# RG-LRU gates as tanh of the half argument, and another order of the recurrent pipeline's steps

## The diff under test

The two sigmoid gates become tanh of half the argument, with halved biases, since sigmoid(z) = (1 + tanh(z/2)) / 2. The affine part goes into what reads them: the exponentials get halved constants as both scale and bias, and the products with i and xc become (i + 1) * a2 and 0.5 * a2 * xc. The steps are then issued in a fixed list in place of the turn-by-turn one.

```diff
-    for (col, mul) in ((SC_CM8, -8.0), (SC_C16, -16.0), (SC_C8, 8.0)):
+    for (col, mul) in ((SC_CM8, -4.0), (SC_C16, -8.0), (SC_C8, 4.0)):
...
+    SC_HBA, SC_HBI = 64, 72
+    A('dve', lambda e: e.tensor_scalar(out=sc[:, SC_HBA:SC_HBA + 8], in0=cp[:, CP_BA:CP_BA + 8], scalar1=0.5,
+                                       scalar2=None, op0=ALU.mult), reads=['cp'], writes=['sc_hba'])
...
-                A('act', lambda e: e.activation(out=dst[:, t2 * 512:(t2 + 1) * 512], in_=PS[pb][:], func=AF.Sigmoid,
-                                                bias=cp[:, bcol + m:bcol + m + 1]),
+                A('act', lambda e: e.activation(out=dst[:, t2 * 512:(t2 + 1) * 512], in_=PS[pb][:], func=AF.Tanh,
+                                                bias=sc[:, bcol + m:bcol + m + 1], scale=0.5),
...
-        steps.append(lambda: A('act', lambda e: e.activation(out=a2[:], in_=rr[:], func=AF.Exp,
-                                                             scale=sc[:, SC_C16 + m:SC_C16 + m + 1]),
+            return lambda: A('act', lambda e: e.activation(out=out[:], in_=rr[:], func=func, scale=ap_, bias=ap_),
...
+        st['a2'] = expo(a2, AF.Exp, SC_C16)
+        st['T'] = expo(tt_, AF.Tanh, SC_C8)
+        st['a'] = expo(rr, AF.Exp, SC_CM8)
...
-        steps.append(lambda: A('dve', lambda e: e.tensor_tensor(out=a2[:], in0=a2[:], in1=ii[:], op=ALU.mult),
+        st['u1'] = lambda: A('dve', lambda e: e.scalar_tensor_tensor(out=a2[:], in0=ii[:], scalar=1.0, in1=a2[:],
+                                                                     op0=ALU.add, op1=ALU.mult),
...
-        steps.append(lambda: A('dve', lambda e: e.tensor_tensor(out=a2[:], in0=a2[:], in1=xc[:], op=ALU.mult),
+        st['u2'] = lambda: A('dve', lambda e: e.scalar_tensor_tensor(out=a2[:], in0=a2[:], scalar=0.5, in1=xc[:],
+                                                                     op0=ALU.mult, op1=ALU.mult),
...
+    ORDER = [('F', 'proj0'), ('F', 'proj1'), ('B', 'a2'), ('F', 'conv0'), ('B', 'T'), ('F', 'conv1'), ('B', 'a'),
+             ('B', 'om'), ('F', 'conv2'), ('B', 'sqrt'), ('F', 'conv3'), ('F', 'xcb'), ('B', 'u1'), ('B', 'u2'),
+             ('B', 'yr0'), ('F', 'g_rr0'), ('B', 'yr1'), ('F', 'g_rr1'), ('F', 'g_ii0'), ('F', 'g_ii1'),
+             ('B', 'scan'), ('B', 'mult')]
     units = [(m, hf) for m in range(8) for hf in range(2)]
-    for (m, hf) in units:
-        fr = rec_front(m, hf)
-        for i_ in range(max(len(fr), len(prev_back))):
-            if i_ < len(fr):
-                fr[i_]()
-            if i_ < len(prev_back):
-                prev_back[i_]()
+    for (m, hf) in units + [(None, None)]:
+        fr = rec_front(m, hf) if m is not None else None
+        for (w_, nm) in ORDER:
+            d_ = fr if w_ == 'F' else prev_back
+            if d_ is not None:
+                d_[nm]()
```

More of the change, by code:

```diff
@@ L246, in build_nc @@
     bp = alloc("bp", [128, BP_W], BF16)
-    sc = alloc("sc", [128, 64], F32)
+    sc = alloc("sc", [128, 96], F32)
     lng = alloc("lng", [128, D], F32)
@@ L322, in build_nc @@
     CKEYS = ['sc_c%d' % c for c in (SC_CM8, SC_C16, SC_C8)]
+    SC_HBA, SC_HBI = 64, 72
+    A('dve', lambda e: e.tensor_scalar(out=sc[:, SC_HBA:SC_HBA + 8], in0=cp[:, CP_BA:CP_BA + 8], scalar1=0.5,
+                                       scalar2=None, op0=ALU.mult), reads=['cp'], writes=['sc_hba'])
+    A('dve', lambda e: e.tensor_scalar(out=sc[:, SC_HBI:SC_HBI + 8], in0=cp[:, CP_BI:CP_BI + 8], scalar1=0.5,
+                                       scalar2=None, op0=ALU.mult), reads=['cp'], writes=['sc_hbi'])
     ring_i = [0]
@@ L605, in rec_front @@
         xc, xcb = T['xc'], T['xcb']
-        steps = []
+        st = {}
         def proj(t2):
@@ L625, in proj, with gate @@
             return f
[L626 to L629, removed]
+        st['proj0'], st['proj1'] = proj(0), proj(1)
+        st['conv0'] = lambda: A('dve', lambda e: e.tensor_scalar(out=xc[:], in0=xp[:, b0:b0 + HT], scalar1=cw[:, 3:4],
+                                                                 scalar2=cb, op0=ALU.mult, op1=ALU.add),
+                                reads=xrk + ['cp'], writes=[('xc', u)])
         for j in range(3):
-            steps.append(lambda j=j: A('dve', lambda e: e.scalar_tensor_tensor(
+            st['conv%d' % (j + 1)] = lambda j=j: A('dve', lambda e: e.scalar_tensor_tensor(
                 out=xc[:], in0=xp[:, b0 - 3 + j:b0 - 3 + j + HT], scalar=cw[:, j:j + 1], in1=xc[:],
-                op0=ALU.mult, op1=ALU.add), reads=xrk + ['cp', ('xc', u)], writes=[('xc', u)]))
-        steps.append(lambda: A('act', lambda e: e.copy(out=xcb[:], in_=xc[:]), reads=[('xc', u)], writes=[('xcb', u)]))
-        def gate(wbd, dst, bcol, kname, t2):
+                op0=ALU.mult, op1=ALU.add), reads=xrk + ['cp', ('xc', u)], writes=[('xc', u)])
+        st['xcb'] = lambda: A('act', lambda e: e.copy(out=xcb[:], in_=xc[:]), reads=[('xc', u)], writes=[('xcb', u)])
+        def gate(wbd, dst, bcol, bkey, kname, t2):
             def f():
@@ L641, in f @@
                   reads=[('xcb', u), 'bp'], writes=[psk(pb)])
-                A('act', lambda e: e.activation(out=dst[:, t2 * 512:(t2 + 1) * 512], in_=PS[pb][:], func=AF.Sigmoid,
-                                                bias=cp[:, bcol + m:bcol + m + 1]),
-                  reads=[psk(pb), 'cp'], writes=[(kname, u, t2)])
-            return f
-        for (wbd, dst, bcol, kname) in ((wa_bd, T['rr'], CP_BA, 'rr'), (wi_bd, T['ii'], CP_BI, 'ii')):
+                A('act', lambda e: e.activation(out=dst[:, t2 * 512:(t2 + 1) * 512], in_=PS[pb][:], func=AF.Tanh,
+                                                bias=sc[:, bcol + m:bcol + m + 1], scale=0.5),
+                  reads=[psk(pb), bkey], writes=[(kname, u, t2)])
+            return f
+        for (wbd, dst, bcol, bkey, kname) in ((wa_bd, T['rr'], SC_HBA, 'sc_hba', 'rr'),
+                                              (wi_bd, T['ii'], SC_HBI, 'sc_hbi', 'ii')):
             for t2 in range(2):
-                steps.append(gate(wbd, dst, bcol, kname, t2))
-        return steps
+                st['g_%s%d' % (kname, t2)] = gate(wbd, dst, bcol, bkey, kname, t2)
+        return st
     def rec_back(m, hf):
@@ L671, in rec_back @@
-        steps.append(lambda: A('act', lambda e: e.activation(out=a2[:], in_=a2[:], func=AF.Sqrt),
-                               reads=[('a2', u)], writes=[('a2', u)]))
-        steps.append(lambda: A('dve', lambda e: e.tensor_tensor(out=a2[:], in0=a2[:], in1=ii[:], op=ALU.mult),
-                               reads=[('a2', u)] + ik_all, writes=[('a2', u)]))
-        steps.append(lambda: A('dve', lambda e: e.tensor_tensor(out=a2[:], in0=a2[:], in1=xc[:], op=ALU.mult),
-                               reads=[('a2', u), ('xc', u)], writes=[('a2', u)]))
+        st = {}
@@ new lines, in expo @@
+        def expo(out, func, col):
+            ap_ = sc[:, col + m:col + m + 1]
+            return lambda: A('act', lambda e: e.activation(out=out[:], in_=rr[:], func=func, scale=ap_, bias=ap_),
+                             reads=rk_all + CKEYS, writes=[('a2', u)] if out is a2 else (tk_all if out is tt_ else rk_all))
+        st['a2'] = expo(a2, AF.Exp, SC_C16)
+        st['T'] = expo(tt_, AF.Tanh, SC_C8)
+        st['a'] = expo(rr, AF.Exp, SC_CM8)
+        st['om'] = lambda: A('dve', lambda e: e.scalar_tensor_tensor(out=a2[:], in0=a2[:], scalar=1.0, in1=tt_[:],
+                                                                     op0=ALU.add, op1=ALU.mult),
+                             reads=[('a2', u)] + tk_all, writes=[('a2', u)])
@@ new lines, in rec_back @@
+        st['sqrt'] = lambda: A('act', lambda e: e.activation(out=a2[:], in_=a2[:], func=AF.Sqrt),
+                               reads=[('a2', u)], writes=[('a2', u)])
+        st['u1'] = lambda: A('dve', lambda e: e.scalar_tensor_tensor(out=a2[:], in0=ii[:], scalar=1.0, in1=a2[:],
+                                                                     op0=ALU.add, op1=ALU.mult),
+                             reads=[('a2', u)] + ik_all, writes=[('a2', u)])
+        st['u2'] = lambda: A('dve', lambda e: e.scalar_tensor_tensor(out=a2[:], in0=a2[:], scalar=0.5, in1=xc[:],
+                                                                     op0=ALU.mult, op1=ALU.mult),
+                             reads=[('a2', u), ('xc', u)], writes=[('a2', u)])
@@ L685, in scan @@
                   writes=['hcar'])
-        steps.append(scan)
+        st['scan'] = scan
         def yr(t2):
@@ L703, in yr @@
             return f
-        steps += [yr(0), yr(1)]
-        steps.append(lambda: A('dve', lambda e: e.tensor_tensor(out=recT[:, m, hf * HT:(hf + 1) * HT], in0=ii[:],
+        st['yr0'], st['yr1'] = yr(0), yr(1)
+        st['mult'] = lambda: A('dve', lambda e: e.tensor_tensor(out=recT[:, m, hf * HT:(hf + 1) * HT], in0=ii[:],
                                                                 in1=tt_[:], op=ALU.mult),
```

(25 more changed lines are left out.)

## What the kernel has to compute

```python
xc = causal_depthwise_conv(xr, conv_w, conv_b)          # 4 taps
xb = xc.reshape(B, S, 16, 64)
r = sigmoid(einsum('bsni,nij->bsnj', xb, w_a) + b_a)
i = sigmoid(einsum('bsni,nij->bsnj', xb, w_i) + b_i)
log_a = -8.0 * r * softplus(-lru_lambda)
a = exp(log_a)
u = sqrt(-expm1(2.0 * log_a)) * (i * xc)
h[t] = a[t] * h[t-1] + u[t]                             # associative scan
rec_out = h * gelu(yr)
```

## The kernel as it stood

| what | before |
|---|---|
| time, median of 2 runs | 2105.38 us (2064.01 to 2146.75) |
| profiled execution: time | 2046.09 us |
| profiled execution: span of the core shown | 2044.6 us |
| PE busy | 1461.5 us (71%) |
| ACT busy | 877.2 us (43%) |
| DVE busy | 761.5 us (37%) |
| chain that ended last, by engine | PE 49%, ACT 20%, DMA 13%, issue 10%, DVE 8% |

### Profiler output for the unedited kernel

One profiled execution on the slowest core, in us unless ns is written; L12 is line 12 of the kernel. 1 busy time (PEld: TensorE's weight loads), 2 busy tenths in 40 slices (PEclk: granted clock), 3 DMA queues, 4 the chain that ended last, 5 costly groups with the idle time before them and its releaser, 6 DMA issues.

```text
span 2044.6 us, 23233 instructions; the slowest of 8 cores (1998.4 to 2044.6 us)
## 1 busy us (share of the span) xinstructions
PE 1461.5 (71%) x7936; PEld 673.8 (33%) x7936; DVE 761.5 (37%) x1133; ACT 877.2 (43%) x1220; POOL 226.8 (11%) x269
## 2 busy tenths in 40 slices
PE   1786677666777664443455999966666798999997
PEld 1333343333333331111112344422232343443433
DVE  1323334434434444545554323226631141321414
ACT  0006675665565656888888321204430021121211
POOL 1010000000000000000000011010023314143230
PEclk9997898998888877777777999978887899999999
DMA  8241010100100000111111244254269949799791
GB/s 127 36 47 11 6 11 6 12 6 6 11 6 6 6 1 5 11 16 16 10 11 11 27 42 42 21 79 97 62 92 142 137 76 126 88 132 116 97 131 41
DMA packets 264530, 98.35 MB, mean 48 GB/s; under 512 B 250592, under 2 KB 254688, under 8 KB 264416
## 3 DMA queue, kind: packets, MB, share of 16 engines
q0 software_dynamic: 259088, 77.68, 38.7%
q1 hardware_dynamic: 5328, 19.20, 2.7%
HBM read 166.13 MB, written 8.39 MB: 85 GB/s over the span
## 4 chain that ended last, share of the span: by engine, by line
PE 49%; ACT 20%; DMA 13%; issue 10%; DVE 8%; ACTq 0%; DVEq 0%; POOL 0%; POOLq 0%
ACT PT L478 9%; PE ps L423 7%; DMA ring<-w_gate 7%; PE psS L750 5%; PE ps L750 5%; PE psS L903 5%; PE ps L497 4%; PE ps L903 4%; PE ps L921 4%; PE psS L921 4%; PE ps L397 3%; DMA ring<-w_up 3%; DMA xb<-x 3%; PE psS L696 2%; DVE xc L631 2%
## 5 line engine op out<-in xcount | busy, mean ns | idle before, releaser
L478 ACT ACTIVATE PT<-psS,cp 128x1024 bf16<-128x1024 f32 (+2 forms) x448 | 322.4, 787 | 46.6 <-PE psS L465 42.8
L497 PE MATMUL ps<-v_sb,PT 128*128 128x129 bf16 x2176 | 190.0, 233 | 155.9 <-ACT PT L478 84.7
L497 PEld LDWEIGHTS ps<-v_sb,PT 128*128 128x128 bf16 x2176 | 139.3, 103 | 238.7 <-issue 236.9
L903 PE MATMUL psS<-x1T,ring 128*128 128x512 bf16 x704 | 168.3, 398 | 40.8 <-DMA ring<-w_gate 39.3
L423 PE MATMUL ps<-xT,ring 128*128 128x512 bf16 x512 | 152.4, 451 | 30.5 <-ACT kT L427 14.8
L330 POOL DMA_DIRECT2D ring<-w_in x48 | 42.1, 879 | 1096.9 <-PE psS L465 509.5
L903 PE MATMUL ps<-x1T,ring 128*128 128x512 bf16 x704 | 158.1, 379 | 7.5 <-DMA ring<-w_gate 4.8
L639 PE MATMUL psS<-xcb,bp 128*128 128x512 bf16 x47 | 24.2, 584 | 194.0 <-ACT xcb L634 194.0
L465 PE MATMUL psS<-qT,kT 64*128 64x512 bf16 (+3 forms) x640 | 117.5, 381 | 0.0
L903 PEld LDWEIGHTS psS<-x1T,ring 128*128 128x128 bf16 x704 | 70.0, 102 | 137.1 <-issue 66.5
L427 ACT CAST qT<-ps 128x512 bf16<-128x512 f32 x32 | 18.8, 586 | 212.4 <-PE ps L423 212.4
(11 more groups left out here) (131 smaller groups left out, 2129.3 us busy)
## 6 DMA issues: line engine op xcount, KB each, us to landing
ring<-w_gate POOLq DMA_DIRECT2D x88, 256.0 KB, 12.7
ring<-w_up POOLq DMA_DIRECT2D x88, 256.0 KB, 12.7
ring<-w_in POOLq DMA_DIRECT2D x48, 256.0 KB, 4.6
xin<-x SPq DMA_DIRECT2D x16, 512.0 KB, 3.9
out<-yb SPq DMA_DIRECT2D x16, 512.0 KB, 2.7
xb<-x POOLq DMA_DIRECT2D x16, 256.0 KB, 3.9
wdn<-w_down POOLq DMA_DIRECT2D x2, 1536.0 KB, 21.2
wdn<-w_down POOLq DMA_DIRECT2D x2, 1280.0 KB, 29.5
```

Source lines behind the costliest of these rows:

```text
L478: A('act', lambda e, sl=sl, cs=cs, ce=ce, bias=bias, sv=sv: e.activation(out=PT[sl][:, :, cs:ce], in_=sv[:, :, cs:ce], func=AF.Exp, bias=b ...
L497: ins = e.matmul(acc, PT[sl][:, c, qi * 128:(qi + 1) * 128], v_sb[:, kb, h, 0:129], start=(kb == 0 and a % 3 == 0), stop=(kb == qb), skip_ ...
L903: ins = e.matmul(PS[pb][:], wt[:, kc, :], x1T[:, kc, tq * 512:(tq + 1) * 512], start=(kc == 0), stop=(kc == 7))
```

## Forecast, written ahead of the run

ScalarE was taken to set the recurrent stage's pace. Loads saved, 5.1 us a unit, less 0.4 given back make 4.7, 75 us in 16 units: from about 2055 to 1980 us, range 1945 to 2035.

## Measured

New time over old: 0.9595, so faster.

| | before | after |
|---|---|---|
| time, median | 2060.29 us (10 runs, 2041.04 to 2146.75) | 1997.47 us (13 runs, 1961.23 to 2089.93) |
| ratio after / before | | 0.9595, 95% interval 0.9542 to 0.9648 |
| profiled execution: time, span | 2046.09, 2044.6 us | 1997.47, 1995.9 us |

The kernel is faster by 4.05%, 83 us of 2060.

The account below looks back on a forecast made before the run.

Parts of the forecast that it names:

- tanh would be found in gelu's table: Recurrent stage: tanh shares gelu's table, so three loads stay a unit (exp/tanh, sqrt, gelu), four fewer than seven.
- ScalarE sets the pace: Recurrent stage: ScalarE is busy 33.35 of 40 us, TensorE 13.76, so ScalarE bounds the stage.
- four loads fewer are 5.1 us a unit: Recurrent stage: four activation-table loads of 1.283 us fall away per unit, 5.1 us.
- the activations stay as long as they were: ScalarE in the recurrent stage: the activations stay as many and as long.
- a loss of 0.4 us a unit: Second gelu waits for its projection, which starts only after the first gate matmul: 0.4 us per unit given back.
- The length of a unit: Recurrent stage: first to last gate load is 345.7 us, taken as 15 units of 23.05 us.
- the case in which tanh is not in gelu's table: Two loads more switch gelu and tanh, one or none falls away at exp: about 20 us per unit, 2007 us.

## Review

### Why the prediction was right, and where its sum was not

The forecast was 1980 us, 75 us less, with a range of 1945 to 2035; the kernel took 1997.47 us in the median, and the ratio of 0.9595 is 83 us less. Direction and size held, the size in part by luck.

- **Which loads stay.** The prediction said that tanh would be found in gelu's table, so that three table loads a unit stay of seven. They did: exponentials, square root, gelu. Of the tables the Trainium skill says, on the page "ScalarE: Activation LUTs" in the section on table sets, that exp and tanh share a set, and it tells its readers to batch activations by set. The traces agree with both: no load stands between the exponentials and their tanh, and the four loads that fell away were those of the alternation between sigmoid and gelu.

- **What a load is worth.** The step that did not hold in full is "ScalarE sets the pace", and with it that four loads fewer are 5.1 us a unit. In the old order, the tanh gates alone removed the same four loads and gave 3.24 us of the 5.13 (22.28 to 19.04 us a unit in the mean over the stage, 53 us in all; 3.5 us in mid-stage). A sigmoid in place of the gelu, which leaves the gelu out, took the alternation of tables away too and gave the same, 18.98 us. ScalarE was busy 33.35 of 40 us in the stage, but in nine of 14 units the chain of waits passed through only three of the seven loads and the end of a fourth; in the other five, where the first projection of yr was done sooner, through five. The others ran beside TensorE's projections of yr and VectorE's convolution. A smaller miss beside it: the prediction let the activations stay as long as they were, but the two exponentials and the tanh between them took 0.09 us more each, 0.28 us a unit.

- **What the order is worth.** The prediction gave the new order nothing of its own and counted it as a loss of 0.4 us a unit, for the second gelu's wait for its projection. The new order alone, with sigmoid gates and still six loads of seven, took 3.72 us a unit off, 60 us in all. 2.75 us of it come from the steps behind the cast: the first gelu, whose projection is ready early, fills the 0.8 us in which ScalarE had waited for the first gate matmul, and one load falls away. 1.06 us come from the steps up to the cast: both copies of xr go ahead of the exponentials, the convolution starts earlier, and the product that feeds the square root is no longer late (1.2 us of idle time a unit became 0.2).

- **Why the two do not add up.** The main cause of the outcome is both parts together: the tanh gates alone gave 53 us and the new order alone 60, 113 in sum, and 83 were measured. The larger piece of the 30 us between is a load counted twice: the new order alone already removes one of the four loads that the tanh gates remove, 1.283 us a unit, 20 us in 16. The rest is no more than the intervals of the ratios leave open. A unit in mid-stage, taken as the time in which ScalarE is busy and the time in which it is idle (rounded), shows the same:

| | unit in mid-stage, us | ScalarE busy, us | ScalarE idle, us |
|---|---|---|---|
| before | 22.8 | 19.3 | 3.6 |
| tanh gates, old order | 19.4 | 14.2 | 5.1 |
| new order, sigmoid gates | 18.7 | 17.8 | 0.9 |
| changed kernel, core 4 | 16.9 | 14.2 | 2.7 |

The tanh gates took 5.0 us of busy time away and brought 1.6 us of waiting back in the old order, and 3.6 and 1.8 us in the new one. The new order took 1.5 us of busy time, most of it that load, and 2.6 us of waiting away. The waits that come back are for TensorE: in the changed kernel ScalarE waits 1.2 us a unit for the second projection of yr and 1.2 us for those of xr on core 4 (1.65 and 2.4 us on core 1), where the new order with sigmoid gates has 0.3 and nothing. Issuing the second projection of yr ahead of the gates took the first of the two waits away, but the second was then 1.85 us, and a unit took 16.2 us against the 16.9 of core 4.

- **Why the sum came out all the same.** Four loads fewer were forecast as 5.1 us a unit and the waits as 0.4 us more. ScalarE's busy time did fall by 5.1 us, but the waits became 0.8 us less and not 0.4 more: the tanh gates brought back far more waiting than the 0.4 us, and the new order, which was given nothing, took more than that away. The two errors nearly cancelled, which is luck: 4.7 us a unit were forecast, and single cores show 4.0 to 5.4. Two slips beside it. The length of a unit was read as 23.05 us, from the first to the last table load of the gates, but the first unit has one such load and the last three, and so the stretch is longer than 15 units: the loads before the exponentials are 22.83 us apart. And the case in which tanh is not in gelu's table was put at about 2007 us, but the order issues square root, gelu, tanh, gelu and tanh in turn, so five or six loads would stay (the sigmoid gates in this order kept six), which makes about 2020 us or more by the prediction's own terms.

### What to carry to other kernels

A busy share of 80% or more does not say that every instruction of that engine counts: follow the chain of waits through several periods, since they need not be alike, and count which loads stand on it. Where an in-order engine waits for a result of another, put an instruction that is already fed in front of it; here the new order took 2.6 us of waiting out of a unit of 22.8. Two gains on one period are not to be added before it is known what both of them count and which engine takes over.

### What the runs showed of the hardware that was not expected

A switch of tables cost ScalarE its 1.283 us load and no more in the timeline: in the kernel before a gelu ran from 985.61 us for 0.60, the load from 986.23 for 1.28, and the sigmoid behind it began at 987.52. The Trainium skill, on the page "ScalarE: Activation LUTs" in the section on what ACT_TABLE_LOAD costs, adds a drain of about 1380 ns to every switch; the timeline of this case shows none, and the measurement decides.

The exponentials with a pointer as bias beside the one as scale took 1.241 us in place of 1.148, here the kernel before and then the changed one on core 1, with the mean in ns behind the busy us:

```profile
L665 ACT ACTIVATE rr<-rr,sc 128x1024 f32<-128x1024 f32 x4 | 4.6, 1148 | 0.4
```

```profile
L668 ACT ACTIVATE rr<-rr,sc 128x1024 f32<-128x1024 f32 x6 | 7.4, 1241 | 0.6
```

The same page of the Trainium skill says that each such operand adds about 93 ns; here it was 93.

Before, a unit took the same time on all eight cores within 0.02 us; in the one profiled execution of the changed kernel it differs by 1.35 us, and with the second projection of yr issued ahead of the gates the cores agree again within 0.04 us, at a granted clock of 0.80 to 0.81 in the stage. Windows of the changed kernel, core 1 and then core 4: length, busy us and counts of PE, PEld, DVE, ACT and POOL, granted clock, DMA share, GB/s.

```profile
800.00:1040.00 240.00, 142.58 (x463) 53.56 (x461) 155.25 (x123) 184.62 (x208) 11.36 (x13) 0.68 0.16 13
```

```profile
800.00:1040.00 240.00, 130.26 (x508) 53.01 (x507) 167.76 (x133) 201.23 (x226) 12.71 (x15) 0.80 0.16 16
```

The granted clock of this stretch, a mean between its two levels of 1.2 and 2.4 GHz, was 0.68 of full speed on the core with units of 18.26 us and 0.80 on the one with 16.92. On both, TensorE had stood idle for 7.5 to 7.8 us when the first gate matmul of a unit came. From the first gate matmul to the last projection of xr the chain of waits ran over TensorE for 9.6 us on the first and 7.5 us on the second, about half of a unit. That the clock is the cause of the longer unit was not tried, nor why it differs between cores that run the same program.
